# Projection chains issued one attention step earlier, a bias table loaded by head pair, and branch gates by tanh beside the last attention steps

**Profiler page.** How to read it: one execution, slowest core, us unless ns; L and a number is a source line. 1 busy time by engine, 2 the same in 40 slices (tenths; PEclk the granted TensorE clock), 3 DMA queues, 4 the chain that set the end, 5 groups by cost and what they waited for, 6 DMA issues and landing times.

```text
span 2126.0 us, 29364 instructions; the slowest of 8 cores (2120.4 to 2126.0 us)
## 1 busy us (share of the span) xinstructions
PE 2009.8 (95%) x11400; PEld 984.0 (46%) x11400; DVE 858.0 (40%) x1070; ACT 492.9 (23%) x743; POOL 113.9 (5%) x217
## 2 busy tenths in 40 slices
PE   0899999999999889999999999999999999999994
PEld 0454545565666444444444444444444444444441
DVE  0543555643444421112213434444444444444436
ACT  0542367743443421111102310000000000000013
POOL 1000023320000000000000000000000000000000
PEclk9999999999999899999999999999999999999998
DMA  9524333343221354334372834444444444444303
GB/s 187 182 86 70 60 56 65 70 88 93 41 41 31 61 154 84 75 75 86 74 168 50 151 68 80 80 80 80 80 80 80 80 80 74 71 72 72 70 0 158
DMA packets 16119, 178.06 MB, mean 84 GB/s; under 512 B 2288, under 2 KB 2288, under 8 KB 2288
## 3 DMA queue, kind: packets, MB, share of 16 engines
q0 software_dynamic: 10224, 136.32, 35.5%
q1 hardware_dynamic: 5760, 39.87, 5.3%
HBM read 304.10 MB, written 8.39 MB: 147 GB/s over the span
## 4 chain that ended last, share of the span: by engine, by line
PE 93%; DMA 3%; DVE 2%; issue 1%; ACT 0%; SPq 0%; POOL 0%; DVEq 0%; ACTq 0%; POOLq 0%
PE ps L278 56%; PE ps L838 21%; PE ps L513 8%; PE ps L677 3%; DMA hb<-hbias 2%; PE ps L700 1%; PE ps L717 1%; DVE hres L1296 1%; PE ps L442 1%; DMA rbt_s<-rbt 1%; PE ps L569 0%; PE ps L724 0%; PE ps L583 0%; PE ps L580 0%; PE ps L477 0%
## 5 line engine op out<-in xcount | busy, mean ns | idle before, releaser
L1296 DVE TENSOR_TENSOR hres<-hres,ps 128x2048 f32<-128x2048 f32 x128 | 292.9, 2288 | 260.3 <-PE ps L838 260.3
L278 PE MATMUL ps<-uT_own,wslot_a 128*128 128x512 bf16 x1536 | 348.6, 382 | 2.6 <-DVE uT_own L1332 1.4
L838 PE MATMUL ps<-wslot_b,hid_b 128*128 128x512 bf16 x1024 | 236.0, 384 | 18.3 <-DVE hres L1296 18.3
L278 PEld LDWEIGHTS ps<-uT_own,wslot_a 128*128 128x128 bf16 x1536 | 150.4, 98 | 183.9 <-issue 8.1
L278 PE MATMUL ps<-uT_own,wslot_d 128*128 128x512 bf16 x1024 | 231.5, 379 | 0.0
L838 PE MATMUL ps<-wslot_c,hid_a 128*128 128x512 bf16 x1024 | 231.5, 379 | 0.0
L838 PEld LDWEIGHTS ps<-wslot_b,hid_b 128*128 128x128 bf16 x1024 | 100.8, 99 | 144.2 <-issue 27.6
L838 PEld LDWEIGHTS ps<-wslot_c,hid_a 128*128 128x128 bf16 x1024 | 100.2, 98 | 120.8
L278 PEld LDWEIGHTS ps<-uT_own,wslot_d 128*128 128x128 bf16 x1024 | 100.2, 98 | 120.8
L1053 ACT ACTIVATE rr_a<-ps 128x512 f32<-128x512 f32 x64 | 38.3, 598 | 393.7 <-PE ps L278 393.7
L278 PE MATMUL ps<-uT_own,wslot_c 128*128 128x512 bf16 x576 | 128.6, 379 | 0.0
(11 more groups left out here) (296 smaller groups left out, 2204.9 us busy)
## 6 DMA issues: line engine op xcount, KB each, us to landing
wslot_a<-w_up POOLq DMA_DIRECT2D x8, 2048.0 KB, 24.0
wslot_c<-w_down POOLq DMA_DIRECT2D x8, 2048.0 KB, 16.3
wslot_d<-w_up POOLq DMA_DIRECT2D x8, 2048.0 KB, 24.3
wslot_b<-w_down POOLq DMA_DIRECT2D x8, 2048.0 KB, 16.2
wslot_a<-w_gate POOLq DMA_DIRECT2D x6, 1536.0 KB, 11.3
hres<-xw SPq DMA_DIRECT2D x8, 1024.0 KB, 13.8
wslot_b<-w_gate POOLq DMA_DIRECT2D x5, 1536.0 KB, 11.4
wslot_c<-w_gate POOLq DMA_DIRECT2D x5, 1536.0 KB, 11.2
```

Source lines behind the costliest of these rows:

```text
L278: ins = e.matmul(out, lhsT=lhs[i], rhs=rhs[i], start=i == 0, stop=i == len(lhs) - 1)
L838: ins = e.matmul(bk[4 + cg], lhsT=hid[fb % 2][:, k, t * 128:(t + 1) * 128], rhs=sb[:, k, cg * 512:(cg + 1) * 512], start=k == 0, stop=k == 3)
L1296: e.tensor_tensor(out=hres[:, t, :], in0=hres[:, t, :], in1=ps[:, 2048:4096], op=ALU.add).then_inc(y_d, 1)
```

**Starting point.**

| what | value |
|---|---|
| time, median of 3 (lowest to highest) | 2129.18 us (2127.84 to 2129.44) |
| profiled execution, its own time / span of its slowest core | 2127.6 us / 2126.0 us |
| busy share of the span: TensorE, VectorE, ScalarE, GpSimd | 95%, 40%, 23%, 5% |
| chain of waits that ended last: TensorE, DMA, VectorE, issue | 93%, 3%, 2%, 1% |
| of it, the load of the bias table `rbt` | 1% |
| middle of attention, 503 to 696 us: TensorE busy, granted clock | 193.00 of 193.00 us, 1.00 |
| mean granted TensorE clock of the core | 0.989 |

**Computes.**

```python
def mixer_block(u, w_in, lb, hg_norm_w, rel_bias, w_branch_a, w_branch_b, w_out):
    z = u @ w_in
    hq, hf, hi, hg, aq, ak, av, gates = jnp.split(z, SPLIT_POINTS, axis=-1)
    ...                                   # HGRN2 recurrence on hq, hf, hi, gated by silu(hg): y_a
    ya = chunk_band_attention(to_heads(aq, AT_HEADS), to_heads(ak, AT_HEADS),
                              to_heads(av, AT_HEADS), rel_bias)
    y_b = ya.transpose(0, 2, 1, 3).reshape(B, T, AT_WIDTH)
    gate_a, gate_b = jnp.split(jax.nn.sigmoid(gates), 2, axis=-1)
    merged = gate_a * (y_a @ w_branch_a) + gate_b * (y_b @ w_branch_b)
    return merged @ w_out

# chunk_band_attention: 64-row chunks, each with its own chunk and the 8 before it
#   s = q k / 8 + bias[clipped relative distance];  p = softmax(s);  o = p v
# then h = x + mixer(norm(x)); h = h + square(relu(norm(h) @ w_up)) @ w_down; out = norm(h)
```

**Modification.**

- The 64 projection chains get one running number `g`. Seven are issued before attention instead of eleven, and step `P` issues chain `P + 7`; the order of query/key and value chains, and the packing of their weights, is chosen so that each chain is drained at least a step ahead of the scores or weighted sums that read it. Even chains are drained by ScalarE, odd ones by VectorE.
- The wait for the recurrence's last output moves from the front of attention to step 1.
- Steps 57 to 62 take the gate chains (parts 0 and 1) of the first three half tiles; their nonlinearity runs on ScalarE in steps 58 to 63. The third half tile gets buffers of its own.
- The bias table is loaded by head pair into three buffers in turn. The first lies outside the buffers that the last recurrence steps use, and is loaded during the recurrence.
- `sigmoid(x)` becomes `(1 + tanh(x/2)) / 2`: ScalarE takes the tanh, VectorE computes `(t + 1) * product`, and the halves are put into the recurrence's norm weight (`hgwh`) and into the copy of the transposed attention output.

```diff
-    rbt = L.put("rbt_s", [16, 384], F32)
+    rbt = [L.put("rbt_a", [2, 384], F32)]
...
+    rbt += [L.put("rbt_%s" % c, [2, 384], F32) for c in "bc"]
...
+    g_a.append(L.put("g_a_c", [512], F32, at=top + 32768))
+    g_b.append(L.put("g_b_c", [512], F32, at=top + 32768 + 2048))
...
-    QK_AT = ((0, 0), (1, 0), (2, 0), (2, 1), (3, 1), (4, 0), (5, 0), (5, 1))
-    V_AT = ((0, 1), (1, 1), (3, 0), (4, 1))
+    QK_AT = ((0, 0), (1, 0), (1, 1), (2, 1), (3, 0), (4, 0), (4, 1), (5, 1))
+    V_AT = ((0, 1), (2, 0), (3, 1), (5, 0))
+    def at_chain(g):
+        if g < 6:
+            return (("p", 0, 0), ("p", 0, 2), ("p", 0, 3), ("v", 0, 0), ("v", 0, 1), ("v", 0, 2))[g]
+        j, c = (g - 6) // 8, (g - 6) % 8
+        if j % 2 == 0:
+            return (("v", j // 2, 3), ("p", j, 1), ("p", j, 4), ("v", j // 2, 4), ("p", j + 1, 0), ("v", j // 2, 5),
+                    ("p", j + 1, 2), ("p", j + 1, 3))[c]
+        return (("p", j, 1), ("p", j, 4), ("p", j + 1, 0), ("p", j + 1, 2), ("p", j + 1, 3), ("v", j // 2 + 1, 0),
+                ("v", j // 2 + 1, 1), ("v", j // 2 + 1, 2))[c]
...
-            e.wait_ge(p_o, 16)
-            e.wait_ge(p_u, 16)
-            e.wait_ge(l_ya, 16)
-            e.dma_start(out=rbt, in_=rbt_d).then_inc(rbt_in, 16)
+            for j in range(8):
+                if j == 0:
+                    e.wait_ge(hp_s, 16)
+                elif j == 1:
+                    e.wait_ge(p_o, 16)
+                    e.wait_ge(p_u, 16)
+                elif j >= 3:
+                    e.wait_ge(td_s, 8 * (j - 2))
+                e.dma_start(out=rbt[j % 3], in_=rbt_d[:, 2 * j:2 * j + 2, :]).then_inc(rbt_in[j % 3], 16)
...
-            pe_at_chain(e, -1, 6)
             pe_o(e, 15)
-            pe_at_chain(e, -1, 7)
+            pe_at_chain(e, 6)
             pe_ms(e, 15)
-            for c in range(8, 11):
-                pe_at_chain(e, -1, c)
...
         def wait_at_drained(e, g):
+            e.wait_ge(td_c if g % 2 else ta_c, g // 2 + 1)
...  # pe_at_chain
+            elif g == 6:
+                e.wait_ge(d_T, t_before(16))
+            elif g == 7:
+                e.wait_ge(d_om, 16)
...  # pe_scores
+            if qt in (0, 4):
+                last = 8 * j + (5 if j % 2 else 2) if qt == 0 else 8 * j + (7 if j % 2 else 8)
+                wait_at_drained(e, max(last, 5))
+                wait_at_drained(e, max(last, 5) - 1)
...  # pe_weighted
+            if j % 2 == 0 and qt in (0, 2, 4, 6):
+                last = {0: 8 * j + 5, 2: 8 * j + 6, 4: 8 * j + 9, 6: 8 * j + 11}[qt]
+                wait_at_drained(e, last)
+                wait_at_drained(e, last - 1)
...  # pe_attn
-                if j < 6 or (j == 6 and qt < 5):
-                    pe_at_chain(e, j, qt)
-                elif j == 7 and qt in (1, 4):
-                    pe_gate(e, 0, (qt - 1) // 3)
+                if P + 7 < N_AT:
+                    pe_at_chain(e, P + 7)
+                elif P < 63:
+                    pe_gate(e, (P - 57) // 2, (P - 57) % 2)
...  # pe_gate: banks and waits
-            b = 4 * (1 - i % 2) + (part + 2) % 4
+            b = 6 + part if i < 3 and part < 2 else 4 * (i % 2) + part
...
         def pe_gates(e):
             e.wait_ge(l_ya, 16)
+            e.wait_ge(td_t, 64)
             for i in range(32):
-                for part in range(2 if i == 0 else 0, 4):
+                for part in range(2 if i < 3 else 0, 4):
...
+        def act_gate(e, i, part):
+            b = 6 + part if i < 3 else 4 * (i % 2) + part
+            e.wait_ge(g_p, g_count(i, part))
+            e.activation(out=(g_b if part else g_a)[g_buf(i)], in_=bk[b], func=AF.Tanh, scale=0.5).then_inc(ga_g, 1)
         def act_attn(e):
-            e.wait_ge(l_ya, 16)
-            act_at_drain(e, -1, 8)
-            act_at_drain(e, -1, 10)
             for P in range(64):
+                if P == 1:
+                    e.wait_ge(l_ya, 16)
                 act_probs(e, P)
-                if qt % 2 == 1 and (j < 6 or (j == 6 and qt <= 5)):
-                    act_at_drain(e, j, qt - 1)
+                if P + 6 < N_AT:
+                    if P % 2 == 0:
+                        act_at_drain(e, P + 6)
+                elif P >= 58:
+                    act_gate(e, (P - 58) // 2, (P - 58) % 2)
...  # dve_attn
-            e.wait_ge(l_ya, 16)
-            dve_at_drain(e, -1, 9)
-            e.wait_ge(rbt_in, 16)
             dve_bias(e, 0)
...
+                if P == 1:
+                    e.wait_ge(l_ya, 16)
+                if P % 2 == 1 and P + 6 < N_AT:
+                    dve_at_drain(e, P + 6)
...  # dve_gates
-                e.tensor_tensor(out=g_a[u], in0=g_a[u], in1=bk[b], op=ALU.mult).then_inc(gd_a, 1)
+                e.scalar_tensor_tensor(out=g_a[u], in0=g_a[u], scalar=1.0, in1=bk[b], op0=ALU.add, op1=ALU.mult).then_inc(gd_a, 1)
```

More of the change, by code:

```diff
@@ L88, in build_nc @@
     hgw = L.put("hgw_s", [1], F32)
+    hgwh = L.put("hgwh", [1], F32)
     crep = L.put("crep_s", [16], F32)
@@ L153, in build_nc @@
     Vext = [L.put("Vext_a", [12, 4, 65], BF16)]
-    PT = [L.put("PT_a", [2, 640], BF16)]
+    rbt = [L.put("rbt_a", [2, 384], F32)]
     assert L.off <= top + 16384
     L.off = top + 16384
-    rbt = L.put("rbt_s", [16, 384], F32)
+    PT = [L.put("PT_a", [2, 640], BF16)]
+    rbt += [L.put("rbt_%s" % c, [2, 384], F32) for c in "bc"]
     tmpS = [L.put("tmpS_%s" % c, [2, 384], F32) for c in "ab"]
@@ L160, in build_nc @@
     rcp = L.put("rcp", [4], F32)
-    assert L.off <= top + 49152
+    assert L.off <= top + 32768
     L.off = H_off
@@ L203, in slot_of, with g_buf, g_count @@
         return (0, 2, 3, 1)[(u - U_MLP) % 4]
-    QK_AT = ((0, 0), (1, 0), (2, 0), (2, 1), (3, 1), (4, 0), (5, 0), (5, 1))
-    V_AT = ((0, 1), (1, 1), (3, 0), (4, 1))
[L211 to L216, removed]
+    QK_AT = ((0, 0), (1, 0), (1, 1), (2, 1), (3, 0), (4, 0), (4, 1), (5, 1))
[9 more added lines that the diff above has]
+                ("v", j // 2 + 1, 1), ("v", j // 2 + 1, 2))[c]
+    N_AT = 64
+    def g_buf(i):
+        return 2 if i == 2 else i % 2
+    def g_count(i, part):
+        if i >= 3:
+            return 4 * i + part + 1
+        return 2 * i + part + 1 if part < 2 else 6 + 2 * i + part - 1
     w_count = []
@@ L249, in build_nc @@
         l_sb, l_ya = sem("l_sb"), sem("l_ya")
-        rbt_in = sem("rbt_in")
+        rbt_in = [sem("rbt_in_%s" % c) for c in "abc"]
         t_c, t_s, t_o, t_t = [sem("t_" + c) for c in ("c", "s", "o", "t")]
@@ L293, in sync_program @@
                 x_tile(i)
-            e.wait_ge(p_o, 16)
-            e.wait_ge(p_u, 16)
-            e.wait_ge(l_ya, 16)
-            e.dma_start(out=rbt, in_=rbt_d).then_inc(rbt_in, 16)
+            for j in range(8):
[7 more added lines that the diff above has]
+                e.dma_start(out=rbt[j % 3], in_=rbt_d[:, 2 * j:2 * j + 2, :]).then_inc(rbt_in[j % 3], 16)
             e.wait_ge(td_t, 64)
-            for t in range(6):
+            for t in (0, 1, 2, 3, 5, 4):
+                if t == 4:
+                    e.wait_ge(gd_m, 3)
                 e.dma_start(out=hres[:, t, :], in_=xw[1024 + t * 128:1152 + t * 128, :]).then_inc(h_in[t], 16)
@@ L337, in wait_unit_used @@
             elif u < U_GT:
-                e.wait_ge(t_c, (11, 27, 32, 43, 59, 64)[u - U_AT])
+                e.wait_ge(t_c, (12, 25, 32, 44, 57, 64)[u - U_AT])
             elif u < U_OUT:
-                e.wait_ge(g_p, 8 * (u - U_GT + 1))
+                e.wait_ge(g_p, 8 * (u - U_GT + 1) if u > U_GT else 10)
             elif u < U_MLP:
@@ L410, in pool_program @@
                 e.memset(PT[P % 2][0:64, :, 576:640], 0.0).then_inc(tp_z, 1)
-                for at, u in ((2, 15), (18, 16), (24, 17), (34, 18), (50, 19), (56, 20)):
+                for at, u in ((6, 15), (19, 16), (26, 17), (38, 18), (51, 19), (58, 20)):
                     if P == at:
@@ L609, in pe_own @@
                 else:
-                    pe_at_chain(e, -1, 3 * (n - 14))
+                    pe_at_chain(e, 3 * (n - 14))
                 if n:
@@ L616, in pe_own @@
                 else:
-                    pe_at_chain(e, -1, 3 * (n - 14) + 1)
+                    pe_at_chain(e, 3 * (n - 14) + 1)
                 if n:
@@ L623, in pe_own, with at_bank, pe_at_chain @@
                 else:
-                    pe_at_chain(e, -1, 3 * (n - 14) + 2)
-            pe_at_chain(e, -1, 6)
+                    pe_at_chain(e, 3 * (n - 14) + 2)
             pe_o(e, 15)
-            pe_at_chain(e, -1, 7)
+            pe_at_chain(e, 6)
             pe_ms(e, 15)
-            for c in range(8, 11):
-                pe_at_chain(e, -1, c)
-        def at_bank(j, c):
-            return bk[c % 3] if j < 0 and c < 8 else bk[6 + chain_no(j, c) % 2]
+        def at_bank(g):
+            return bk[g % 3] if g < 6 else bk[6 + g % 2]
         def wait_at_drained(e, g):
[L638 to L649, removed]
+            e.wait_ge(td_c if g % 2 else ta_c, g // 2 + 1)
+        def pe_at_chain(e, g):
+            if g < 3:
```

(134 more changed lines are left out.)

**Forecast.** The prediction took TensorE to bound the kernel, with about 30 us lost at attention's two ends and 8 us staying. About 22 us won from 2129.2 gave 2107 us, expected between 2102 and 2113.

**Outcome.** The kernel now needs 1.0% less time.

The changed kernel takes 2106.6 us (median of 5) against 2128.3 us before in the same comparisons: ratio 0.9895, 95% interval 0.9881 to 0.9910, so 21.7 us or 1.0% faster. The forecast was 2107 us. The profiled execution took 2105.7 us; its slowest core, now core 4 (core 3 before), has a span of 2104.1 us and a mean granted clock of 0.993.

The account below looks back on a forecast made before the run.

Parts of the forecast that it names:

- TensorE bounds the kernel, and no work is removed, only idle time and slow clock: Whole kernel: TensorE is busy without a gap mid-attention at clock 1.00; about 30 us are lost at attention's two ends.
- The start: about 2.1 us of wait left, for the recurrence's last product: Attention's start: the chain behind step 0 waits 2.5 us for that product; minus 0.4 for the scores, 2.1 stays.
- The end: step 63, the last, stays bare, with 4.3 us idle and some 2 us of slow clock: Attention's end: 5.0 us from step 63's scores to the first gate row, 4.3 idle, some 2 of slow clock behind.
- The sum: some 30 us lost before, 8 of them to remain, 22 won: Attention's two ends: about 30 us lost before, 8 us stay, about 22 won, giving 2107 us.
- The risk: new waits for drained chains that hold TensorE in each step: Attention's 64 steps: drain waits of 0.5 us each would cost 32 us, giving 2139 us; chance of slower 0.02.
- Tanh between exponentials may cost table loads: ScalarE during attention: table loads of 1.28 us each, a few us at worst beside 4.3 us steps.

**Why the prediction was right.**

The kernel gained 21.7 us, 1.0%, because TensorE no longer stands idle, nor at half its clock, while attention's last steps wait for their own softmax. Before, nine of the last eleven steps had no matrix chain beside them, and the clock there read 0.50 (1.2 GHz) for whole stretches, from 724 to 733 us for one. Covering four of these steps takes the projection chains that used to stand in front of attention, and covering four more takes further gate chains; undone one at a time, with the rest of the change kept, the first cost 11.2 us (2117.8 us) and the second 10.5 us (2117.1 us).

Point by point:

- **TensorE bounds the kernel, and no work is removed, only idle time and slow clock.** Right. TensorE's idle time around attention's two ends fell from 19.1 to 5.6 us, 13.5 us. The slow clock, estimated as busy time times the missing share of the clock, cost 0.04 x 22.2 + 0.06 x 10 + 0.13 x 42.9 + 0.34 x 11.8 = 11.1 us before and 0.11 x 15.7 + 0.24 x 10.9 = 4.3 us after. The estimate is rough: with the last steps cut finer (717 to 756 us: 24.8 us busy at 0.75; 756 to 765: 9.0 at 0.76) it gives 9.9 us before.
- **Where the time was won.** Time marks need no estimate. On the slowest core of each kernel, the stretch from the recurrence's last mean square to the first row of the gates fell from 756.05 - 471.10 = 284.95 to 747.44 - 466.67 = 280.77 us, 4.2 us, though it now holds five chains more (17.3 us): 21.5 us won. The gate stage gave nothing: less the 64 rows done earlier (13.8 us), it took 756.05 to 1084.80, 314.9 us, before and 747.44 to 1062.89, 315.5 us, after. Another 0.9 us was there at the last mean square already (471.10 to 466.67, less one chain of 3.49 us that moved), and is no gain that the runs show: the cores of one execution are 1.7 to 2.9 us apart there. Together that is 21.9 us, the difference of the two spans (2126.0 and 2104.1).
- **The start: about 2.1 us of wait left, for the recurrence's last product.** The wait was right (2.2 us), but no slow clock was counted behind it. The chain that follows took 5.30 us instead of 3.45, so the start still loses 4.1 us. This term of the sum was half its size.
- **The end: step 63, the last, stays bare, with 4.3 us idle and some 2 us of slow clock.** 3.4 us idle and 2.6 us of slow clock were measured, 6.0 against 6.3. The 4.3 was misread: in the trace before, TensorE was busy for 1.9 of the 5.0 us from this step's scores to the first gate row, so 3.1 were idle.
- **The sum: some 30 us lost before, 8 of them to remain, 22 won.** The terms as they stand give 29.6 - 8.4 = 21.2, rounded up to 22. Two of them were off, and the errors cancel: about 10 us remained instead of 8, since the slow clock at the start was left out, and about 31 had been lost instead of 30 (21.0 won between the marks and 9.9 left). So the mechanism was right, and the fit to 0.4 us is partly luck. The gain is that of all cores, not of the slowest alone: over eleven runs before and four after, the median core went from 2125.7 to 2103.2 us.
- **The risk: new waits for drained chains that hold TensorE in each step.** Did not happen. From 485 to 690 us TensorE is busy for 205.00 of 205.00 us at a clock of 1.00.
- **Tanh between exponentials may cost table loads.** It cost none: a single load of 1.28 us stands before the first gate function in both kernels, the sigmoid's at 753.16 before and the tanh's at 723.26 now, beside a TensorE that is full. With sigmoid in the new schedule there is a load at each turn between exponential and sigmoid, ScalarE sets a step of 4.55 us against 4.31, and the kernel takes 2108.2 us: tanh is worth 1.6 us by the medians, which the noise of those runs does not separate from nothing, and is not the cover itself.

One thing the prediction did not see is how the early load of the table and the move of chains from the front of attention to its end depend on each other. Loading only the first head pair's 384 KB late, with all else as changed, cost 6.8 us (2113.4 us), about as much as the whole late table of 3 MB had lost at this place before (4.8 us idle and 1.5 of slow clock). The load lasts 3.4 us instead of 11.8 on the cores shown, but no chains stand in front of it any more. That this is the reason is argued from the traces; no run had the late pair with the chains still in front. What the runs do show is that the parts do not add: undone one by one they cost 6.8, 10.5 and 11.2 us, 28.5 in all, more than the 21.7 of the whole. That the last two alone make 21.7 is chance.

**What to carry to other kernels.**

Where each step's softmax is covered by a matmul chain of another stage, count the chains against the steps: a step without one costs its own latency, here 2.4 to 2.8 us against 0.9 us of work, and slows the chain behind it (4.8 to 5.7 us instead of 3.45 behind two to four such steps). Move filler from the front of the stage to its end, or borrow it from the next stage, but first load early what the front used to hide. Choose for the borrowed work a function that shares its table with what already runs on ScalarE, or its loads can make that engine the bound.

**What the runs showed of the hardware.**

- A gap of 2.2 us in TensorE's work was followed by a lower clock on some cores and not on others. In the changed kernel all cores have this gap; from 469 to 485 us the granted clock was 1.00 on cores 0, 3 and 7, 0.89 on cores 1, 2, 4 and 5, and 0.92 on core 6. On core 4 a chain of 16 rows then took 5.30 us instead of 3.45, so a gap of 2.2 us can cost nearly twice its length. The slow part read 0.50 (1.2 GHz) from 470 to 472 us, and TensorE had been busy without a break from 440 to 462 us ahead of the gap. With the late table pair the stretch from 469 to 485 us was granted 0.79 on six cores and 0.89 on two, but a second gap of 1.8 to 4.6 us lay in it; on core 4 the chain between the two gaps still ran at 1.00.
- A ScalarE table load of 1.28 us delayed the next function by that and nothing more: with sigmoid a load began at 735.89 and the exponential behind it at 737.18. The Trainium skill, "ScalarE: Activation LUTs", section "What ACT_TABLE_LOAD costs", gives about 1283 ns for the load, which the traces show, and about 1380 ns for a drain with it, 2.66 us for every switch. The drain does not show here: a step of 4.55 us held two loads and 2.0 us of functions, which leaves no room for it.
